# A hybrid decoder layer on 8 cores: the sums of squares of x from its transposed copy in place of a load by tokens

## The chip, the cores and the metric

The kernel runs on all 8 cores of one Trainium2 chip. Its time is the device time of the slowest core in microseconds (us). Each core has TensorE (PE; its weight loads are shown as PEld), VectorE (DVE), ScalarE (ACT), GpSimd (POOL) and SyncE (SP), which here only issues transfers. The eight cores run the same program on their own data and don't talk to each other.

## The reference

One layer of a decoder with two token mixers side by side. With 512 tokens of 1024 features:

```
h    = RMSNorm(x)                      # x * rsqrt(mean(x^2) + 1e-6) * g, one mean for each token
proj = h @ w_in                        # q,k,v of attention; q,k,v,o of mLSTM; i,f; two gates
A    = block-sparse causal attention(rope(q), rope(k), v) @ w_branch_attn
M    = (RMSNorm(mLSTM(silu(conv(q)), silu(conv(k)), v, i, f)) * sigmoid(o)) @ w_branch_mlstm
x    = x + (sigmoid(g_a) * A + sigmoid(g_m) * M) @ w_out
x    = x + ConvGLU(RMSNorm(x))         # up to 2 x 2816, causal conv of width 3, SiLU gate, down
out  = RMSNorm(x)
```

The change concerns the first line: the mean of the squares of x over the 1024 features of each token.

## The kernel before

Each core owns 64 tokens and computes everything that they need: keys and values of the whole window of 512 tokens, and all the rest for its own 64 (66 or 69 with the tokens ahead that the convolutions want). The window of x is held transposed, features on the partitions: `x_win` has 8 parts of 128 features x 512 tokens (`KT` = 8). The norm's factor for a token, `rstd`, isn't applied to x but later, to the products.

Products are made in three parts. ScalarE rounds an operand to its upper half (`split_hi`, L627, for weights; L642 for x, which also multiplies by g), VectorE or GpSimd subtracts that to get the lower half (L525 and L610 for weights, L915 for x), and TensorE adds hi x hi, lo x hi and hi x lo. The weights come in 66 blocks of 1 MB (`load(n)`, L533 to L540), loaded by SyncE in a fixed order into slots; a slot is loaded again when the block in it has been used.

TensorE follows the list `ORDER`. It begins with 32 steps ("kv", 0) to ("kv", 31): eight each for the values and keys of mLSTM (VM, KM) and the keys and values of attention (KA, VA), four for the first weight block of a product and four for the second. So steps 0 to 3 use block 0, which is loaded and split in four pieces (L544 to L546, L648, L921), steps 4 to 7 block 1, steps 8 to 11 block 2. Small products stand between: the product for the gates i and f after step 3 (L1395), the spread of `rstd` over the partitions after step 8 (L1408), the gates' sum and the product QM after step 9. VM's banks are evicted by ScalarE with `rstd` as the factor (L680).

How `rstd` comes about:

- SyncE loads x a second time, by tokens (`xt`, L552 and L553, four transfers of 512 KB), after blocks 1 and 2. Ahead of these it has issued x_win's parts 0 to 3 in one transfer each, and parts 4 to 7 in one of 1 MB (L547).
- ScalarE squares the core's own tokens (`x_own`, L653), then the four parts of `xt`; each square adds up its row (`accum_out`), so a token's sum of squares falls into one column of `ss` (L657). Then it takes the root (L659, `root_ready`) and makes the upper half of block 3.
- VectorE works on the angles of the rotary embedding from L884 on (160 columns each, lines L895 to L905, every operation waiting for the one before), waits for `root_ready`, and turns `root` into `rstd` with one Newton step (`newton`, L870 to L877). Behind that, in the same program, stand the lower halves of block 2 and block 3.
- GpSimd has the setup, a cast of the mask, then the casts of the own tokens' h (L601, L602), and its share of the lower halves from block 4 on.
- SyncE waits for `root_ready` before it loads `valid_s` (L559), and block 6 stands behind that. `valid_s` lies in the region that `xt` used.

Of the kernel before, what the change touches and what calls it, by code (L numbers as in the profile page):

```python
# [22 lines left out]
P = 128  # L23
# [15 lines left out]
WIN = SEQ  # L39
# [27 lines left out]
LEAD, LATE_LEAD = 4, 6  # L67

# [129 lines left out]
def plan_banks():  # L198
# [19 lines left out]
    for item in ORDER:  # L218
        name = item[0]
        attended |= name == "BA"  # L220
        if name == "kv":
# [42 lines left out]
def build(nc, xT, x_tok, x_own_in, params, g_final, w_if, key_mask, valid, w, out):  # L264
    plan = plan_banks()
    ctx = ExitStack()
    with ctx:
# [33 lines left out]
        xt = place("xt", [P, NT, D], F32, at_a)  # L301
# [77 lines left out]
        seed_i = small("seed_i", [NQ, MH], I32)  # L379
        ss, root, var, rstd, newt = (small(n, [P, NP_]) for n in ("ss", "root", "var", "rstd", "newt"))  # L380
# [46 lines left out]
        x_loaded = [sem(f"x_loaded{c}") for c in range(KC + 1)]  # L427
        xt_loaded, xown_loaded, gf_loaded, x2_moved = [sem(f"xt_loaded{t}") for t in range(NT)], sem("xown_loaded"), sem("gf_loaded"), sem("x2_moved")
# [101 lines left out]
        def _(sp):  # L530
# [16 lines left out]
            sp.dma_start(x_win[:, KC:KT, :], xT[:, KC:KT, :]).then_inc(x_loaded[KC], 16)  # L547
# [4 lines left out]
            for t in range(NT):  # L552
                sp.dma_start(xt[:, t, :], x_tok[:, t, :]).then_inc(xt_loaded[t], 16)  # L553
# [27 lines left out]
        def _(pool):  # L581
# [3 lines left out]
            pool.memset(ones_r[:, :], 1.0)  # L585
            pool.memset(eps[:, :], EPS).then_inc(eps_ready, 1)
# [7 lines left out]
                                    base=Q0 - (NT - 1) * P, pattern=[[1, NQ]], channel_multiplier=-1))  # L594
            pool.wait_ge(mask_loaded, 16)
# [18 lines left out]
        def _(act):  # L614
# [23 lines left out]
            for k in range(KT):  # L638
                if k <= KC:

                    act.wait_ge(x_loaded[k], 16)
# [11 lines left out]
            act.activation(x_own[:, :], x_own[:, :], ACT.Square, accum_out=ss[0:NQ, NT:NT + 1])  # L653
            split_hi(2)
            for t in range(NT):
                act.wait_ge(xt_loaded[t], 16)
                ins = act.activation(xt[:, t, :], xt[:, t, :], ACT.Square, accum_out=ss[:, t:t + 1])  # L657
            link(ins)
# [630 lines left out]
        def _(pe):  # L1289
# [94 lines left out]
            for item in ORDER:  # L1384
# [12 lines left out]
                if name == "gates":  # L1397

                    wait_bank(pe, tag)
                    wait_freed(pe, ("gates_if",))  # L1400
                    pe.matmul(B(tag)[0:N_IF, :], par[:, PAR_SUM:PAR_SUM + N_IF], gate_parts[:, :], start=True,
                              stop=True).then_inc(fullsem(tag), 1)
                if name == "rstd":
# [224 lines left out]
```

## Time and profile before

| what | value |
|---|---|
| time, median of 3 runs | 291.3 us (289.96 to 291.31) |
| the profiled execution's own time | 290.51 us |
| its span, slowest core (core 2) | 289.0 us |
| spans of the eight cores | 285.2 to 289.0 us |
| TensorE busy | 270.1 us, 93% |
| VectorE, ScalarE, GpSimd busy | 200.3, 180.9, 86.7 us |
| moved by transfers | 72.29 MB, mean 250 GB/s |
| slowest chain: TensorE, VectorE, transfers | 60%, 15%, 11% of the span |

The span is from the first to the last instruction of a core; the time of the execution also has what lies around it. "Busy" is a sum over the whole span and says nothing about which wait ends last in a stretch, so what a change in the first 45 us is worth is read from the timelines of that stretch. In a timeline row the first number is the start, the second the duration, and the bracket at the end gives how long the engine had been idle and what released it.

### The profile page before, as it was taken

The numbers are of one execution on the slowest core, as the hardware profiler recorded it, in microseconds if no ns is written. First come the engines' busy times: TensorE is split into PE (matmuls) and PEld (weight loads), VectorE is DVE, ScalarE is ACT, GpSimd is POOL, SyncE is SP. The second block draws the span as 40 slices with busy tenths as digits, with TensorE's granted clock in tenths as the row PEclk, the third lists the DMA queues.
The fourth block names the chain that finished last, engine by engine and source line by source line (L and its number), as shares of the span: only waits on it lengthen the run. The fifth ranks groups of instructions, "written<-read, shape, count | busy, mean of one in ns | idle before, by whom it ended". The sixth has DMA issues, their size and how long they took to land.

```text
span 289.0 us, 4501 instructions; the slowest of 8 cores (285.2 to 289.0 us)
## 1 busy us (share of the span) xinstructions
PE 270.1 (93%) x1327; PEld 180.3 (62%) x1327; DVE 200.3 (69%) x355; ACT 180.9 (63%) x261; POOL 86.7 (30%) x46
## 2 busy tenths in 40 slices
PE   4698989999899989999999999999999999999990
PEld 4484865787578868778655685656566665663320
DVE  0567785988867477555659899866699996675503
ACT  2547689546243586726589878438999699735401
POOL 1000008059006000784230002864400438950000
PEclk9699999999869999999999999999999999999997
DMA  6999991277820421199499999999999999999931
GB/s 89 278 310 361 308 341 35 122 277 214 296 87 0 145 86 62 29 310 312 168 315 291 336 333 337 297 378 335 330 331 330 386 330 323 339 337 344 341 126 36
DMA packets 11830, 72.29 MB, mean 250 GB/s; under 512 B 1365, under 2 KB 1621, under 8 KB 3743
## 3 DMA queue, kind: packets, MB, share of 16 engines
q1 hardware_dynamic: 11583, 71.73, 75.5%
q10 hardware_dynamic: 224, 0.28, 0.3%
q8 instruction: 11, 0.18, 0.3%
q14 instruction: 12, 0.10, 0.1%
HBM read 71.48 MB, written 0.26 MB: 248 GB/s over the span
## 4 chain that ended last, share of the span: by engine, by line
PE 60%; DVE 15%; DMA 11%; issue 6%; SPq 3%; ACT 3%; DVEq 1%; ACTq 0%
PE ps L1321 12%; PE ps L1316 12%; PE ps L1317 12%; DMA w_slot<-w 11%; PE ps L1291 5%; PE ps L1292 5%; PE ps L1293 5%; DVE w_lo L525 2%; PE ps L1328 2%; DVE cacc L1049 2%; SPq L546 2%; ACT ps L708 1%; PE ps L1502 1%; PE ps L1488 1%; PE ps L1443 1%
## 5 line engine op out<-in xcount | busy, mean ns | idle before, releaser
L610 POOL TENSOR_TENSOR w_lo<-w_slot,w_hi 128x1024 fp32r<-128x1024 f32 x30 | 83.1, 2801 | 128.8 <-ACT w_hi L627 128.8
L627 ACT ACTIVATE w_hi<-w_slot 128x2048 fp32r<-128x2048 f32 x51 | 96.3, 1917 | 26.8 <-DMA w_slot<-w 15.0
L525 DVE TENSOR_TENSOR w_lo<-w_slot,w_hi 128x2048 fp32r<-128x2048 f32 x36 | 83.1, 2331 | 4.7 <-ACT w_hi L627 2.5
L1316 PE MATMUL ps<-w_hi,h_hi 128*66 128x512 f32 x136 | 53.9, 397 | 0.1
L1317 PE MATMUL ps<-w_lo,h_hi 128*66 128x512 f32 x136 | 53.6, 394 | 0.0
L1321 PE MATMUL ps<-w_hi,h_lo 128*66 128x512 f32 x136 | 37.0, 394 | 0.0
L1291 PE MATMUL ps<-hT_hi,w_hi 128*128 128x512 f32 x64 | 26.7, 417 | 1.2 <-DVE w_lo L525 1.2
L1316 PEld LDWEIGHTS ps<-w_hi,h_hi 128*66 128x66 f32 x136 | 18.6, 136 | 12.7 <-issue 1.4
L1292 PE MATMUL ps<-hT_lo,w_hi 128*128 128x512 f32 x64 | 26.4, 412 | 0.0
L1321 PEld LDWEIGHTS ps<-w_hi,h_lo 128*66 128x66 f32 x136 | 18.4, 137 | 12.6
L1293 PE MATMUL ps<-hT_hi,w_lo 128*128 128x512 f32 x64 | 26.2, 410 | 0.0
L1248 DVE SCALAR_TENSOR_TENSOR cv<-ps,par,cv 128x64 f32<-128x64 f32 x88 | 18.9, 277 | 10.2 <-ACT cv L822 8.9
L1317 PEld LDWEIGHTS ps<-w_lo,h_hi 128*66 128x66 f32 x136 | 18.6, 137 | 11.5
L1291 PE MATMUL ps<-w_hi,hT_hi 128*128 128x512 f32 x48 | 19.4, 405 | 2.2 <-DVE w_lo L525 1.3
L1544 PE MATMUL ps<-w_slot,glu 128*64 128x512 f32 x88 | 19.8, 596 | 0.3 <-DMA w_slot<-w 0.3
L1292 PE MATMUL ps<-w_lo,hT_hi 128*128 128x512 f32 x48 | 18.8, 392 | 0.0
L1293 PE MATMUL ps<-w_hi,hT_lo 128*128 128x512 f32 x48 | 18.7, 390 | 0.0
L822 ACT ACTIVATE cv<-ps,par 128x64 f32<-128x64 f32 x44 | 10.2, 316 | 11.9 <-DVE glu L1257 11.9
L1291 PEld LDWEIGHTS ps<-hT_hi,w_hi 128*128 128x128 f32 x64 | 12.8, 200 | 4.5 <-issue 1.6
L1293 PEld LDWEIGHTS ps<-hT_hi,w_lo 128*128 128x128 f32 x64 | 12.7, 199 | 2.9
L1292 PEld LDWEIGHTS ps<-hT_lo,w_hi 128*128 128x128 f32 x64 | 12.8, 199 | 2.8
L1544 PEld LDWEIGHTS ps<-w_slot,glu 128*64 128x64 f32 x88 | 6.0, 136 | 11.5 <-issue 11.3
(258 smaller groups left out, 376.7 us busy)
## 6 DMA issues: line engine op xcount, KB each, us to landing
w_slot<-w SPq DMA_DIRECT2D x62, 1024.0 KB, 14.6
xt<-x_tok SPq DMA_DIRECT2D x4, 512.0 KB, 16.5
x_win<-xT SPq DMA_DIRECT2D x4, 256.0 KB, 7.3
w_slot<-w SPq DMA_DIRECT2D x4, 256.0 KB, 8.1
x_win<-xT SPq DMA_DIRECT2D x1, 1024.0 KB, 10.4
x_own<-x_own SPq DMA_DIRECT2D x1, 264.0 KB
x<-x_own SPq DMA_DIRECT2D x1, 264.0 KB
gF<-g_final SPq DMA_DIRECT2D x2, 128.0 KB, 11.4
```

What stands on the lines that cost most here:

```text
L525: eng.tensor_tensor(lo(n), raw(n), hi(n).bitcast(F32), ALU.subtract).then_inc(done, 1)
L610: ins = pool.tensor_tensor(lo(n)[:, cols], raw(n)[:, cols], hi(n)[:, cols].bitcast(F32), ALU.subtract)
L627: act.activation(hi(n), raw(n), ACT.Copy).then_inc(hi_ready, 1)
L822: ins = act.activation(cv[:, u % 2, t, :], T(tag, 4, NQ)[:, t, HALO:], ACT.Copy, scale=par[:, c:c + 1])
L1248: ins = dve.scalar_tensor_tensor(cv[:, u % 2, t, :], T(tag, 4, NQ)[:, t, HALO - sh:NQ - sh], par[:, c:c + 1], cv[:, u % 2, t, :], ALU.mult ...
L1291: pe.matmul(dst, l_hi, r_hi, start=start, stop=False)
L1292: pe.matmul(dst, l_hi, r_lo, start=False, stop=False)
L1293: return pe.matmul(dst, l_lo, r_hi, start=False, stop=stop)
L1316: pe.matmul(dst, hi(k), wh[:, k, :], start=first and k == 0, stop=False)
L1317: pe.matmul(dst, hi(k), wl[:, k, :], start=False, stop=False)
L1321: ins = pe.matmul(dst, lo(k), wh[:, k, :], start=False, stop=last and k == KC - 1)
L1544: ins = pe.matmul(B(("DN",))[OWN * n:OWN * n + OWN, :], glu[:, 2 * c + j, :], wv[:, 2 * j + n, :], start=c == 0 and j == 0, stop=c == NU - ...
```

## The change

The transfers of x by tokens go. In their place:

- ScalarE squares the eight parts of `x_win` into `sq` (128 features x 512 tokens each), after the square of `x_own` and ahead of block 2's upper half.
- GpSimd adds the eight parts of `sq` into the first, seven additions of 128x512, each waiting for the one before.
- TensorE sums that over the 128 partitions: eight products with a column of ones, 64 tokens each, placed between steps 6 and 7 (`SUMS_AT` = 6). They go to bank 6.
- ScalarE copies the four columns of sums to `ss` and goes on to the root as before.
- The second half of `x_win` is loaded by four transfers of 256 KB in place of one of 1 MB, each with its own semaphore, and ScalarE waits for each.

```diff
@@ -65,6 +65,7 @@
 OUT_SPLIT = 320
 UP_BANKS = 6, 7, 0, 1
 LEAD, LATE_LEAD = 4, 6
+SUMS_AT = 6
 
 
 PAR_G1, PAR_G2, PAR_MG = 0, KT, 2 * KT
@@ -218,6 +219,8 @@
     for item in ORDER:
         name = item[0]
         attended |= name == "BA"
+        if item == ("kv", SUMS_AT):
+            use(("sums",), 6)
         if name == "kv":
             done = item[1] == SUBS - 1
             if item[1] % 8 < 4:
@@ -298,7 +301,7 @@
 
 
         at_a = region(2 * SLOT)
-        xt = place("xt", [P, NT, D], F32, at_a)
+        sq = place("sq", [P, KT, WIN], F32, at_a)
         rows = place("rows", [MH, 6, WIN], F32, at_a)
         valid_s = place("valid_s", [MH, WIN], F32, at_a + 6 * WIN * 4)
         pen = place("pen", [MH, WIN], F32, at_a + 7 * WIN * 4)
@@ -377,6 +380,7 @@
         gcol, expm = small("gcol", [P, NT, MH]), small("expm", [NQ, MH])
         den, dinv, ssm = small("den", [NQ, 2]), small("dinv", [NQ, 2]), small("ssm", [NQ, MH])
         seed_i = small("seed_i", [NQ, MH], I32)
+        ones_m = small("ones_m", [P, 1])
         ss, root, var, rstd, newt = (small(n, [P, NP_]) for n in ("ss", "root", "var", "rstd", "newt"))
         half_rstd, q_scale = small("half_rstd", [NQ, 1]), small("q_scale", [NQ, 1])
         nrm = small("nrm", [P, 8, 4])
@@ -424,8 +428,9 @@
         bank_full = [sem(f"bank_full{b}") for b in range(8)]
         bank_free = [sem(f"bank_free{b}") for b in range(8)]
         w_loaded = [sem(f"w_loaded{s}") for s in range(len(slots))]
-        x_loaded = [sem(f"x_loaded{c}") for c in range(KC + 1)]
-        xt_loaded, xown_loaded, gf_loaded, x2_moved = [sem(f"xt_loaded{t}") for t in range(NT)], sem("xown_loaded"), sem("gf_loaded"), sem("x2_moved")
+        x_loaded = [sem(f"x_loaded{k}") for k in range(KT)]
+        sq_ready, sums_ready, xown_loaded, gf_loaded, x2_moved = (
+            sem("sq_ready"), sem("sums_ready"), sem("xown_loaded"), sem("gf_loaded"), sem("x2_moved"))
         par_loaded, wif_loaded, mask_loaded, valid_loaded = (
             sem("par_loaded"), sem("wif_loaded"), sem("mask_loaded"), sem("valid_loaded"))
         eps_ready, ident_ready, masks_ready, rowc_ready = (
@@ -544,13 +549,12 @@
                 sp.dma_start(x_win[:, k, :], xT[:, k, :]).then_inc(x_loaded[k], 16)
                 part = slice(k * BW, (k + 1) * BW)
                 sp.dma_start(raw(0)[:, part], w[0][:, part]).then_inc(w0_loaded[k], 16)
-            sp.dma_start(x_win[:, KC:KT, :], xT[:, KC:KT, :]).then_inc(x_loaded[KC], 16)
+            for k in range(KC, KT):
+                sp.dma_start(x_win[:, k, :], xT[:, k, :]).then_inc(x_loaded[k], 16)
             sp.dma_start(wif[:, :, :], w_if).then_inc(wif_loaded, 16)
             load(1)
             sp.dma_start(x_own[:, :], x_own_in).then_inc(xown_loaded, 16)
             load(2)
-            for t in range(NT):
-                sp.dma_start(xt[:, t, :], x_tok[:, t, :]).then_inc(xt_loaded[t], 16)
             sp.dma_start(mask_f[:, :], key_mask).then_inc(mask_loaded, 16)
             for n in range(3, len(LOADS)):
                 if n == n_base + 1:
@@ -583,6 +587,7 @@
             link = steps.link
             link(pool.memset(ss[:, :], 1.0))
             pool.memset(ones_r[:, :], 1.0)
+            pool.memset(ones_m[:, :], 1.0)
             pool.memset(eps[:, :], EPS).then_inc(eps_ready, 1)
             link(pool.memset(ident[:, :], 0.0))
             pool.affine_select(out=ident[:, :], in_=ident[:, :], compare_op=ALU.not_equal, fill=1.0, base=0,
@@ -592,6 +597,13 @@
 
             link(pool.affine_select(out=mask_st[:, :], in_=mask_st[:, :], compare_op=ALU.is_ge, fill=NEG,
                                     base=Q0 - (NT - 1) * P, pattern=[[1, NQ]], channel_multiplier=-1))
+
+            for k in range(1, KT):
+                pool.wait_ge(sq_ready, k + 1)
+                ins = pool.tensor_tensor(sq[:, 0, :], sq[:, 0, :], sq[:, k, :], ALU.add)
+                if k < KT - 1:
+                    link(ins)
+            ins.then_inc(sums_ready, 1)
             pool.wait_ge(mask_loaded, 16)
             pool.tensor_copy(mask_b[:, :], mask_f[:, :]).then_inc(masks_ready, 1)
             pool.wait_ge(valid_loaded, 16)
@@ -636,9 +648,7 @@
 
             act.wait_ge(par_loaded, 16)
             for k in range(KT):
-                if k <= KC:
-
-                    act.wait_ge(x_loaded[k], 16)
+                act.wait_ge(x_loaded[k], 16)
                 act.activation(hT_hi[:, k, :], x_win[:, k, :], ACT.Copy, scale=par[:, PAR_G1 + k:PAR_G1 + k + 1]).then_inc(
                     h_hi_ready, 1)
                 if k < KC:
@@ -651,11 +661,13 @@
             act.wait_ge(eps_ready, 1)
             act.wait_ge(xown_loaded, 16)
             act.activation(x_own[:, :], x_own[:, :], ACT.Square, accum_out=ss[0:NQ, NT:NT + 1])
+            for k in range(KT):
+                act.activation(sq[:, k, :], x_win[:, k, :], ACT.Square).then_inc(sq_ready, 1)
             split_hi(2)
-            for t in range(NT):
-                act.wait_ge(xt_loaded[t], 16)
-                ins = act.activation(xt[:, t, :], xt[:, t, :], ACT.Square, accum_out=ss[:, t:t + 1])
-            link(ins)
+
+            wait_full(act, ("sums",))
+            link(act.copy(ss[:, 0:NT], B(("sums",))[:, 0:NT]))
+            act.nop().then_inc(freesem(("sums",)), 1)
             act.activation(root[:, :], ss[:, :], ACT.Sqrt, scale=1.0 / D, bias=eps[:, :]).then_inc(root_ready, 1)
             for n in range(3, LEAD):
                 split_hi(n)
@@ -1400,6 +1412,17 @@
                     wait_freed(pe, ("gates_if",))
                     pe.matmul(B(tag)[0:N_IF, :], par[:, PAR_SUM:PAR_SUM + N_IF], gate_parts[:, :], start=True,
                               stop=True).then_inc(fullsem(tag), 1)
+                if item == ("kv", SUMS_AT):
+
+                    tag = ("sums",)
+                    wait_bank(pe, tag)
+                    pe.wait_ge(sums_ready, 1)
+                    for t in range(NT):
+                        for at in range(0, P, OWN):
+                            c = t * P + at
+                            ins = pe.matmul(B(tag)[at:at + OWN, t:t + 1], sq[:, 0, c:c + OWN], ones_m[:, :],
+                                            start=t == 0, stop=t == NT - 1)
+                    ins.then_inc(fullsem(tag), 1)
                 if name == "rstd":
 
                     wait_bank(pe, tag)
@@ -1608,7 +1631,6 @@
         seen = (k == q) | ((k <= q) & (k >= pad))
         feeds.append({
             "xT": np.ascontiguousarray(x_win.T.reshape(KT, P, WIN).transpose(1, 0, 2)),
-            "x_tok": np.ascontiguousarray(x_win.reshape(NT, P, D).transpose(1, 0, 2)),
             "x_own": np.ascontiguousarray(x_win[Q0:]),
             "params": np.concatenate((params[:, :PAR_POS], p_win.astype(np.int32).reshape(NT + 1, P).T.copy().view(f32),
                                       params[:, PAR_INV:]), 1),
```

What moves on ScalarE, from the second half of x on. In these rows w_hi_47 is block 1's upper half, w_hi_48 block 2's, w_hi_49 block 3's. Before:

```order
11 L642 ACTIVATE hT_hi<-x_win,par 128x512 x3
12 L627 ACTIVATE w_hi_47<-w_slot_141 128x2048 [waits w_loaded1]
13 L653 ACTIVATE x_own,ss<-x_own 66x1024 [waits eps_ready,xown_loaded]
14 L627 ACTIVATE w_hi_48<-w_slot_142 128x2048 [waits w_loaded2]
15 L657 ACTIVATE xt,ss<-xt 128x1024 [waits xt_loaded0]
16 L657 ACTIVATE xt,ss<-xt 128x1024 [waits xt_loaded1]
17 L657 ACTIVATE xt,ss<-xt 128x1024 [waits xt_loaded2]
18 L657 ACTIVATE xt,ss<-xt 128x1024 [waits xt_loaded3]
19 L659 ACTIVATE root<-ss,eps 128x5 [waits act_step]
20 L627 ACTIVATE w_hi_49<-w_slot_143 128x2048 [waits w_loaded3]
```

and now:

```order
13 L652 ACTIVATE hT_hi<-x_win,par 128x512 [waits x_loaded7]
14 L639 ACTIVATE w_hi_47<-w_slot_142 128x2048 [waits w_loaded1]
15 L663 ACTIVATE x_own,ss<-x_own 66x1024 [waits eps_ready,xown_loaded]
16 L665 ACTIVATE sq<-x_win 128x512 x8
17 L639 ACTIVATE w_hi_48<-w_slot_143 128x2048 [waits w_loaded2]
18 L669 COPY ss<-ps 128x4 [waits bank_full6]
19 L670 NO_OP [waits act_step]
20 L671 ACTIVATE root<-ss,eps 128x5
21 L639 ACTIVATE w_hi_49<-w_slot_144 128x2048 [waits w_loaded3]
```

Block 2's upper half stood ahead of the squares and now stands behind them; the wait for four loads is a wait for bank 6, which TensorE fills.

What moves on TensorE, around the end of step 6. Before (the second L1291 row is the first product of step 7):

```order
62 L1291 MATMUL ps<-w_hi_47,hT_hi 128x512
63 L1292 MATMUL ps<-w_lo_153,hT_hi 128x512
64 L1293 MATMUL ps<-w_hi_47,hT_lo 128x512
65 L1291 MATMUL ps<-w_hi_47,hT_hi 128x512 [waits lo_ready]
66 L1292 MATMUL ps<-w_lo_153,hT_hi 128x512
```

and now:

```order
62 L1303 MATMUL ps<-w_hi_47,hT_hi 128x512
63 L1304 MATMUL ps<-w_lo_154,hT_hi 128x512
64 L1305 MATMUL ps<-w_hi_47,hT_lo 128x512
65 L1423 MATMUL ps<-ones_m,sq 64x1 [waits sums_ready]
66 L1423 MATMUL ps<-ones_m,sq 64x1 x7
67 L1303 MATMUL ps<-w_hi_47,hT_hi 128x512 [waits lo_ready]
68 L1304 MATMUL ps<-w_lo_154,hT_hi 128x512
```

The eight small products, with a wait for GpSimd's last addition, stand in front of step 7. VectorE's order is as it was.

## Rows read from the trace of the kernel before

**Rows 1.** The slowest core: its span and mean granted clock.

```profile
core 2: 289.0 us, clock 0.970
```

**Rows 2.** TensorE's timeline, core 2: first and last of steps 4-7, step 8, a stop.

```profile
27.11 0.47 PE L1291 MATMUL ps<-w_hi,hT_hi 128*128 128x512 f32 x1 [1.31 <-DVE w_lo L525]
37.95 0.39 PE L1293 MATMUL ps<-w_hi,hT_lo 128*128 128x512 f32 x1
39.51 0.47 PE L1291 MATMUL ps<-hT_hi,w_hi 128*128 128x512 f32 x1 [1.17 <-DVE w_lo L525]
77.56 0.19 PE L1476 MATMUL ps<-ident,nm 4*66 4x4 f32 x1 [1.03 <-ACT osig L767]
```

**Rows 3.** VectorE's timeline, core 2: angles, var, block 2, L904 again, L966.

```profile
26.77 0.24 DVE L933 TENSOR_SCALAR trig<-trig 128x160 f32<-128x160 f32 x1
33.88 0.73 DVE L904 TENSOR_TENSOR trig<-trig 128x160 f32<-128x160 f32 x1
35.22 0.17 DVE L872 TENSOR_SCALAR var<-ss 128x5 f32<-128x5 f32 x1 [0.27 <-DVE trig L905]
37.07 2.29 DVE L525 TENSOR_TENSOR w_lo<-w_slot,w_hi 128x2048 fp32r<-128x2048 f32 x1 [0.17 <-DVE q_scale L942]
39.97 0.33 DVE L904 TENSOR_TENSOR trig<-trig 128x160 f32<-128x160 f32 x1
48.81 1.61 DVE L966 TENSOR_TENSOR rows<-rows,valid_s 4x512 f32<-4x512 f32 x1 [0.17 <-DVE rows L961]
```

**Rows 4.** ScalarE's timeline, core 2: x, blocks 1 and 2, own square, root.

```profile
18.58 2.57 ACT L642 ACTIVATE hT_hi<-x_win,par 128x512 fp32r<-128x512 f32 x4 [2.56 <-DMA x_win<-xT]
22.54 1.91 ACT L627 ACTIVATE w_hi<-w_slot 128x2048 fp32r<-128x2048 f32 x1 [1.40 <-DMA w_slot<-w]
25.34 0.18 ACT L653 ACTIVATION_READ_ACCUMULATOR x_own<-x_own 66x1 f32 x1
26.64 1.92 ACT L627 ACTIVATE w_hi<-w_slot 128x2048 fp32r<-128x2048 f32 x1 [1.12 <-DMA w_slot<-w]
33.69 0.30 ACT L659 ACTIVATE root<-ss,eps 128x5 f32<-128x5 f32 x1
```

**Rows 5.** SyncE's issues; then a window (last columns: clock, DMA share, GB/s).

```profile
9.46 1.35 SPq L540 DMA_DIRECT2D w_slot<-w  x1
12.48 2.75 SPq L553 DMA_DIRECT2D xt<-x_tok  x4
...
20.00:30.00 10.00, 8.69 (x47) 5.70 (x46) 7.68 (x17) 7.48 (x9) 0.00 (x0) 1.00 1.01 333
```

**Rows 6.** GpSimd's timeline, core 2; then L610's group (busy us, mean ns).

```profile
2.33 0.24 POOL L593 TENSOR_SCALAR_AFFINE_SELECT mask_st<-mask_st 128x66 f32<-128x66 f32 x1 [0.19 <-POOL mask_st L591]
33.82 0.61 POOL L596 CAST mask_b<-mask_f 66x512 bf16<-66x512 f32 x1 [31.24 <-DMA mask_f<-key_mask]
43.23 0.61 POOL L598 TENSOR_SCALAR pen<-valid_s 4x512 f32<-4x512 f32 x1 [8.81 <-DMA valid_s<-valid]
45.11 4.77 POOL L610 TENSOR_TENSOR w_lo<-w_slot,w_hi 128x1024 fp32r<-128x1024 f32 x2
...
L610 POOL TENSOR_TENSOR w_lo<-w_slot,w_hi 128x1024 fp32r<-128x1024 f32 x30 | 83.1, 2801 | 128.8 <-ACT w_hi L627 128.8
```

**Rows 7.** The chain: 8 passes of L1488, 4 passes of L1552.

```profile
116.26 0.84 PE ps L1488 x8
...
283.50 0.59 PE ps L1552 x4
```

**Rows 8.** Core 7: step 4 and two windows; core 2: one window.

```profile
27.18 0.47 PE L1291 MATMUL ps<-w_hi,hT_hi 128*128 128x512 f32 x1 [1.87 <-DVE w_lo L525]
...
27.00:30.00 3.00, 2.82 (x8) 2.28 (x9) 2.10 (x8) 2.49 (x3) 0.00 (x0) 0.66 1.04 316
30.00:33.00 3.00, 3.00 (x12) 2.36 (x11) 2.16 (x9) 2.31 (x4) 0.00 (x0) 0.77 0.99 289
...
78.00:81.00 3.00, 3.00 (x8) 2.35 (x9) 2.69 (x4) 0.20 (x2) 0.00 (x0) 0.50 0.90 292
```

More of the change, by code:

```diff
@@ L261, in split_12bit, with build @@
     return out
-def build(nc, xT, x_tok, x_own_in, params, g_final, w_if, key_mask, valid, w, out):
+def build(nc, xT, x_own_in, params, g_final, w_if, key_mask, valid, w, out):
     plan = plan_banks()
```

## The prediction, made before the changed kernel was run

> **What bounds the kernel now.** I read the cores first: the slowest core spans 289.0 us, and the profiled execution took 290.5 us, so 1.5 us lie around the span [rows 1]. The median of the runs shown is 291.3 us, 0.8 us above that execution; the sum below is made against 290.5. Then TensorE's timeline on that core. After the opening it runs nearly without a gap; its stops are 1.31 us ahead of step 4 (27.11), 1.17 us ahead of step 8 (39.51) and 1.03 us at 77.56 [rows 2]. What delays TensorE before 77 us has next to nothing behind it that could take it up, so I treat a delay at step 8 as a delay of the end.
>
> So the question is what releases step 8. It waits for the lower half of weight block 2, which VectorE makes from 37.07 on. VectorE's program stands in this order: angles, root, Newton steps, block 2. The angles end at 34.95, 0.27 ahead of var at 35.22, though the root was ready at 33.99 [rows 3, 4]. VectorE's own angle work binds the root today, by some 1.2 us; the loads of x by tokens do not. Block 2's upper half is in place at 28.56 [rows 4], long before.
>
> **The loads.** Four transfers of 512 KB go: 2.1 MB, at 333 GB/s 6.3 us of a busy queue [rows 5]. Who would gain? Step 4 waits for block 1, which was issued at 9.46, while the first token load was issued at 12.48 behind block 2 [rows 5]. The upper halves start as the blocks land, block 1's at 22.54 and block 2's at 26.64 [rows 4], in the order of issue; so I take it that block 1 is not brought forward. Block 3 and the later ones land up to 6 us earlier, but no stop of TensorE hangs on them. Gain on the path: 0. The four pieces of the second half of x bring hT_hi forward by at most the 2.56 us that ScalarE waited for them [rows 4]; TensorE then still stops for block 1, so this is worth 0 too. They add three issues of some 0.7 us (four took 2.75 [rows 5]) ahead of block 1's; those stay under transfers already queued. If they did not, block 1 would be later by up to 2 us; that is in the upper end of the range.
>
> **The new chain to the root.** On ScalarE the squares stand after the square of x_own, which ends at 25.52. The scaled copies of 512 columns come every 0.64 us (four in 2.57) [rows 4]; I take 0.62 for a plain square, so the second is ready at 26.8 and the eighth at 30.5. Block 2's upper half now stands behind them, 30.5 to 32.4; nobody wants it before 41.8. GpSimd then adds seven times. Its two-input operation on 128x1024 takes 2.38 us undisturbed (two in 4.77) [rows 6], so 1.19 for 512 columns. Each add but the first waits for the one before; such a step leaves 0.19 us [rows 6].
>
> VectorE works on angles in the same stretch, and rows show that the two disturb each other: the two-input operation L904 took 0.73 us at 33.88, beside a GpSimd cast that ran until 34.43, and 0.33 us at 39.97, alone; L966 took 1.61 us beside a GpSimd operation [rows 3, 6]. The delay fits VectorE waiting for GpSimd's end. GpSimd is held too: its mean over 30 is 2.80 [rows 6]. So between two adds I let one angle operation of 0.33 us pass in place of 0.19. Adds: 7 x 1.19 + 6 x 0.33 = 10.3 us, from 26.9 to **37.2**. VectorE has 20 angle operations from 26.77, nine of them with two inputs; seven of these are pushed to the gaps, and it ends near 39.3, just ahead of the root below.
>
> TensorE finishes step 6 at 35.4 (steps 4 to 7 take 11.0 us for 48 products, 0.229 each [rows 2]; 36 of them, and 0.1 for the end). The wait stands in front of step 7, so step 7 and all behind it is held: **1.9 us idle**. Then come 8 products of one column in 16 passes. Their price is bounded by 0.105 us a pass (8 in 0.84) and 0.147 (4 in 0.59) [rows 7]: 1.7 to 2.4 us; I take 1.7, since these load half as many columns as either. Sums ready 39.0. ScalarE's copy, taken like the root as 0.30, a step of 0.15, the root 0.30 [rows 4]: root ready at 39.85 against 33.99, **5.9 us later**. From var to block 2 takes 1.85 us (35.22 to 37.07), block 2 itself 2.29, TensorE 0.15 after it [rows 2, 3]: step 8 starts at 44.2 against 39.5. That is **+4.7 us**. Seen from TensorE: idle 1.9, sums 1.7, step 7 until 41.8, idle 2.4, less the old idle of 1.2. Bounds: with adds undisturbed (7 x 1.19 + 6 x 0.1 = 8.9) all comes 1.4 us earlier, +3.3; with adds of half GpSimd's mean of 2.80 [rows 6] and 2.4 for the sums it is +6.9.
>
> **Behind the waits.** ScalarE's wait for the sums has the root, block 3's upper half (then 39.9 to 41.8; VectorE wants it at 45.6) and the four evictions of VM behind it, which end near 44.2; step 9 wants their banks at 47. Sync has valid_s waiting for the root, and block 6 behind it, whose slot comes free with step 7 at 41.8, later than the root; that load moves with TensorE. GpSimd's cast of the mask moves from 33.8 to 37.2; it is used after step 15. Its other casts and its first lower half wait for valid_s, which was there at 43.2 behind the queue [rows 6]; now the queue is empty, and they start about when they did. That can give something back: L966 may fall clear of the GpSimd operation, saving 0.9 us in VectorE's chain that makes TensorE wait 1.03 at 77.56. I take half, **-0.4**.
>
> **TensorE's clock.** On core 7 an idle of 1.87 us ahead of step 4 was followed by a granted clock of 0.66 and 0.77 in two stretches of 3 us: (0.34 + 0.23) x 3 = 1.7 us lost [rows 8]. On core 2 after 1.31 us none was lost, while after the short stop at 77.56 it was at 0.50, the 1.2 GHz level [rows 8]. The new idles of 1.9 and 2.4 us, with one-column products beside them, are of the longer kind. The price is 0 to 1.7 us, per core; for the slowest of eight I take **+0.7**.
>
> Sum: 290.5 + 4.7 - 0.4 + 0.7 = **295.5 us**, 1.4% over the median of 291.3.
>
> **Rivals.**
> (a) The forecast: the chain through GpSimd's adds holds step 7, then step 8. 0.53; its own range is 294.3 (no clock, 0.9 given back) to 297.7 (+6.9).
> (b) The adds run undisturbed and the clock holds: +3.3 less 0.4, 293.4 us, or 292.7 where the passes, with their single column, cost 1.0 in place of 1.7. For it: GpSimd's two operations at 45.11 came at 2.38 each though VectorE was busy [rows 6]. Against: VectorE's two-input work lies in the same stretch. 0.15; a fifth of it may be measured within 0.5% of no change.
> (c) VectorE's one-input angle operations are held by GpSimd too. Then one of any kind passes per add, 13 of 20 remain at 37.2, at 0.39 us a piece (20 in 7.8 us net): angles end at 42.3, after the root. Step 8 starts at 46.9: +7.3, or 290.5 + 7.3 - 0.4 + 0.7 = 298.1 us. Against: those with two inputs are the ones whose rows are long. 0.12. The Trainium skill (SBUF — State Buffer, section "Who interferes with whom") says that copies, casts and tensor_scalar can take a two-port mode in which either engine fully blocks the other for the whole instruction, and that an operation with two SBUF inputs contends with GpSimd's reads. The second half of that agrees with L904 and L966; for the first half no row here decides, and by it the time would be that of (c).
> (d) The clock stays low twice on the slowest core: 3.4 us, 298.2. 0.10.
> (e) The other side: the token loads shared the queue with block 1 and held it back. If all 6.3 us stood ahead of it, steps 4 to 8 would move forward by that, and 4.3 would be lost again: 290.5 - 6.3 + 4.3 = 288.5 us. It decides where block 1 lands more than 4.3 us before 22.5. Against: it was issued 3 us ahead of them, and block 2, issued between, landed by 26.64. 0.05.
> The remaining 0.05 is no change, if something between 77 and 289 us takes up the delay.
>
> **How the numbers follow.** A measurement of this kernel can tell about 0.5%, 1.5 us, from no change. Slower by more: (a), most of (b), (c), (d): 0.87. Within: the rest of (b) and the remainder, 0.08. Faster: (e), 0.05. The range reaches from just under (b), 292.4, to just past (c) and (d), 298.8.
>
> **What would show it.** GpSimd: seven adds from about 27 to 37 at a pitch near 1.5 us; a pitch of 1.3 speaks for (b). TensorE: an idle ahead of the sums (1.9) and ahead of step 8 (2.4), step 8 at 44 on core 2. ScalarE's root about 40. VectorE: angles ending before the root's end; after it is (c). Block 1's upper half near 22.5; at 18 it is (e). The prediction is wrong if step 8 starts as before, or if it starts late and the end does not move.

## The result, and the profile after

The changed kernel takes 299.9 us (median of 6 runs, 299.0 to 300.8), the kernel before 291.3 us on the same chip (6 runs, 289.96 to 292.61): **1.030 times as long, 95% interval 1.026 to 1.034**, or 8.6 us. The profiled execution took 299.0 us, 8.5 more than that of before. The forecast was 295.5 and the range ended at 298.8; the sign was right, the size wrong. What happened is the mechanism of rival (c), with more lost to TensorE's clock than was allowed for.

The fastest and the slowest core of the changed kernel:

```profile
core 5: 292.8 us, clock 0.985
core 6: 297.4 us, clock 0.976
```

The fastest of these eight is slower than the slowest of before [rows 1], so no single core explains the result. All rows of after are from core 6. First the timeline of GpSimd, the first two and the last two of seven additions:

```profile
27.64 1.32 POOL L603 TENSOR_TENSOR sq<-sq 128x512 f32<-128x512 f32 x1 [25.02 <-ACT sq L665]
29.16 1.28 POOL L603 TENSOR_TENSOR sq<-sq 128x512 f32<-128x512 f32 x1 [0.20 <-ACT sq L665]
...
35.20 1.30 POOL L603 TENSOR_TENSOR sq<-sq 128x512 f32<-128x512 f32 x1 [0.20 <-POOL sq L603]
36.70 1.28 POOL L603 TENSOR_TENSOR sq<-sq 128x512 f32<-128x512 f32 x1 [0.20 <-POOL sq L603]
```

The pitch is the 1.5 us that was predicted. Now VectorE's timeline in the same stretch, the part that [rows 3] show as operations of 0.24 and 0.33 us:

```profile
27.58 0.24 DVE L945 TENSOR_SCALAR trig<-trig 128x160 f32<-128x160 f32 x1
27.93 1.22 DVE L946 TENSOR_TENSOR trig<-trig 128x160 f32<-128x160 f32 x1
29.25 1.29 DVE L945 TENSOR_SCALAR trig<-trig 128x160 f32<-128x160 f32 x1
30.66 1.46 DVE L946 TENSOR_TENSOR trig<-trig 128x160 f32<-128x160 f32 x1
32.22 1.28 DVE L907 TENSOR_SCALAR trig<-trig 128x160 f32<-128x160 f32 x1
33.61 0.24 DVE L908 TENSOR_SCALAR trig<-trig 128x160 f32<-128x160 f32 x1
33.96 1.22 DVE L909 TENSOR_TENSOR trig<-trig 128x160 f32<-128x160 f32 x1
35.29 1.40 DVE L910 TENSOR_TENSOR trig<-trig 128x160 f32<-128x160 f32 x1
36.79 1.30 DVE L907 TENSOR_SCALAR trig<-trig 128x160 f32<-128x160 f32 x1
38.19 0.46 DVE L908 TENSOR_SCALAR trig<-trig 128x160 f32<-128x160 f32 x1
38.76 0.32 DVE L909 TENSOR_TENSOR trig<-trig 128x160 f32<-128x160 f32 x1
...
42.31 0.24 DVE L917 TENSOR_SCALAR trig<-trig 128x160 f32<-128x160 f32 x1
42.82 0.25 DVE L884 TENSOR_SCALAR var<-ss 128x5 f32<-128x5 f32 x1 [0.27 <-DVE trig L917]
...
45.08 2.29 DVE L530 TENSOR_TENSOR w_lo<-w_slot,w_hi 128x2048 fp32r<-128x2048 f32 x1 [0.17 <-DVE q_scale L954]
```

Read the ends against GpSimd's: the operation of 27.93 ends at 29.15, an addition ended at 28.96 and the next began at 29.16; the operation of 35.29 ends at 36.69, the addition beside it at 36.50 and the next began at 36.70. Each addition holds one angle operation until about its own end, whether that has one input (TENSOR_SCALAR, 0.24 alone, 1.28 to 1.30 here) or two (0.33 alone, 1.22 to 1.46). Only an operation that begins together with an addition gets by: the one of 33.61 takes 0.24, and the addition that begins with it is the longest of the seven (1.39). On all eight cores of this run 56 angle operations are held, seven on each, and the 15 others that stand beside the additions all begin within 0.01 us of one. When the last addition and the cast of the mask behind it (37.93 to 38.55) are over, the durations are those of before. Now ScalarE's timeline:

```profile
23.36 1.91 ACT L639 ACTIVATE w_hi<-w_slot 128x2048 fp32r<-128x2048 f32 x1 [4.59 <-DMA w_slot<-w]
...
40.03 0.16 ACT L669 COPY ss<-ps 128x4 f32<-128x4 f32 x1 [7.61 <-PE ps L1423]
40.36 0.30 ACT L671 ACTIVATE root<-ss,eps 128x5 f32<-128x5 f32 x1 [0.17 <-ACT ss L669]
```

The root is ready at 40.66, and var comes 2.2 us after it: the bracket of var names the angles, as before [rows 3]. So VectorE's own work still binds, only seven microseconds later. TensorE's timeline (first of step 4, the sums, step 7, first of step 8, the product that stood at 77.56 before):

```profile
27.92 0.76 PE L1303 MATMUL ps<-w_hi,hT_hi 128*128 128x512 f32 x1 [3.49 <-DVE w_lo L530]
...
39.29 0.63 PE L1423 MATMUL ps<-ones_m,sq 128*64 128x1 f32 x16
39.85 0.50 PE L1303 MATMUL ps<-w_hi,hT_hi 128*128 128x512 f32 x1
...
47.51 0.56 PE L1303 MATMUL ps<-hT_hi,w_hi 128*128 128x512 f32 x1 [4.62 <-DVE w_lo L530]
...
86.23 0.16 PE L1499 MATMUL ps<-ident,nm 4*66 4x4 f32 x1 [0.56 <-ACT osig L779]
```

Step 8 starts 8.0 us later than in [rows 2], behind one stop of 4.62 us. On this core the sums don't wait for the additions; of the eight only core 5 waits for long, 1.73 us. Windows of this core (columns as in [rows 5], the granted clock is the third from the end) show what the stops did:

```profile
27.00:30.00 3.00, 2.08 (x5) 1.72 (x6) 2.79 (x4) 3.00 (x7) 2.16 (x2) 0.55 1.01 382
30.00:33.00 3.00, 3.00 (x8) 2.32 (x8) 2.78 (x3) 2.41 (x3) 2.59 (x3) 0.50 0.86 341
...
48.00:51.00 3.00, 3.00 (x9) 2.35 (x8) 2.63 (x3) 1.23 (x1) 1.62 (x1) 0.50 0.00 0
```

Since runs shift by where the loads land, the sums below are made from the mean over the eight cores of each run's profiled execution. Runs were made on several chips, each beside the kernel before on the same chip, and the ratio is against that one; the other columns come from one execution each (us; "late stop" is the start of the product that stood at 77.56 before, "rest" what follows it):

| kernel | root ends | var | step 8 | spread of rstd | late stop | rest | span | ratio of times |
|---|---|---|---|---|---|---|---|---|
| before | 34.6 | 35.0 | 39.3 | 42.1 | 77.2 | 209.9 | 287.1 | 1 |
| after | 39.0 | 42.2 | 46.7 | 51.3 | 85.6 | 209.3 | 294.8 | 1.030 |
| no additions | 39.5 | 39.6 | 44.1 | 47.3 | 82.7 | 210.1 | 292.8 | 1.016 |
| additions, nobody waits | 32.5 | 43.1 | 47.4 | 52.1 | 86.5 | 210.2 | 296.6 | 1.031 |
| block 2 first | 39.3 | 45.4 | 41.4 | 46.9 | 86.0 | 210.8 | 296.8 | 1.028 |
| before, block 2 first | 34.6 | 36.7 | 38.1 | 40.8 | 77.5 | 209.8 | 287.2 | 0.998 |
| TensorE adds all parts | 40.1 | 40.2 | 50.0 | 52.7 | 87.1 | 211.3 | 298.3 | 1.031 |
| before, four loads | 34.9 | 35.4 | 40.2 | 43.1 | 77.8 | 211.5 | 289.3 | 0.997 |
| fillers ahead of step 8 | 38.6 | 41.4 | 46.0 | 48.8 | 83.1 | 210.8 | 294.0 | 1.017 |
| before + additions (second) | 34.6 | 42.3 | 46.9 | | 86.2 | 209.0 | 295.2 | 1.032 |
| before + short additions | 34.7 | 36.5 | 40.8 | 44.4 | 79.2 | 209.8 | 288.9 | 1.010 |
| no additions, sums earlier | 35.1 | 35.4 | 40.2 | 43.0 | 77.3 | 209.8 | 287.1 | 1.001 |

(One record of the spread is missing in the run that has a blank.) Before to after, in this table: var comes 7.2 us later, step 8 another 0.2, the way from step 8 to the spread of rstd takes 4.6 in place of 2.8 (+1.7), from there to the late stop 0.8 less, the rest 0.6 less. Together 7.7 us.

What lies between the spread and the late stop is VectorE's. Its timeline, core 6 of the changed kernel:

```profile
53.77 0.69 DVE L1051 TENSOR_TENSOR gate_parts<-ps,rstdF 128x512 f32<-128x512 f32 x1 [2.56 <-ACT rstdF L740]
...
58.39 0.68 DVE L978 TENSOR_TENSOR rows<-rows,valid_s 4x512 f32<-4x512 f32 x1 [0.17 <-DVE rows L973]
...
84.70 0.68 DVE L1070 SCALAR_TENSOR_TENSOR kmT<-ps,cacc 128x512 f32<-128x512 f32 x1
```

From gate_parts to this second kmT VectorE has one wait of length, 2.3 us for a product that itself uses gate_parts; otherwise the rows follow each other with gaps of 0.1 to 0.3 us, and the late product is released just behind. The mean of that stretch, from start to start, is 31.7 us before and 30.9 after, and gate_parts itself moves from 44.0 to 53.1. Of the 0.8 less, 0.5 is L978, which is L966 of before: 0.68 in place of 1.61 on the cores shown [rows 3], 0.68 in place of 1.20 on the mean. The other 0.3 is in VectorE's two lower halves of the stretch, 4.6 in place of 4.8.

### The profile page after: what moved, and what is told of

It reads as the page before. It is cut to its first block, busy times and chain, and to the rows that moved or that the text cites. A ratio compares the mean times of both kernels' runs of the same rounds, so it can differ in the third digit from the quotient of the medians.

```text
span 297.4 us, 4557 instructions; the slowest of 8 cores (292.8 to 297.4 us)
## 1 busy us (share of the span) xinstructions
PE 272.7 (92%) x1343; PEld 181.4 (61%) x1343; DVE 208.5 (70%) x355; ACT 181.0 (61%) x262; POOL 95.4 (32%) x54
## 4 chain that ended last, share of the span: by engine, by line
PE 52%; DVE 21%; DMA 11%; issue 7%; ACT 4%; SPq 2%; DVEq 1%; ACTq 0%
DMA w_slot<-w 11%; PE ps L1333 9%; PE ps L1328 9%; PE ps L1329 9%; PE ps L1567 7%; DVE w_lo L530 4%; PE ps L1303 4%; PE ps L1304 4%; PE ps L1305 4%; DVE cacc L1061 2%; PE ps L1340 2%; ACT ps L720 1%; PE ps L1525 1%; PE ps L1511 1%; PE ps L1466 1%
## 5 line engine op out<-in xcount | busy, mean ns | idle before, releaser
L530 DVE TENSOR_TENSOR w_lo<-w_slot,w_hi 128x2048 fp32r<-128x2048 f32 x36 | 84.8, 2380 | 7.6 <-ACT w_hi L639 5.4
L1303 PE MATMUL ps<-hT_hi,w_hi 128*128 128x512 f32 x64 | 26.1, 408 | 5.0 <-DVE w_lo L530 4.6
L1303 PE MATMUL ps<-w_hi,hT_hi 128*128 128x512 f32 x48 | 20.8, 434 | 4.4 <-DVE w_lo L530 3.5
L1304 PE MATMUL ps<-w_lo,hT_hi 128*128 128x512 f32 x48 | 20.1, 418 | 0.0
L1305 PE MATMUL ps<-w_hi,hT_lo 128*128 128x512 f32 x48 | 19.8, 413 | 0.0
L603 POOL TENSOR_TENSOR sq<-sq 128x512 f32<-128x512 f32 x7 | 9.1, 1303 | 26.2 <-ACT sq L665 25.4
L1303 PEld LDWEIGHTS ps<-w_hi,hT_hi 128*128 128x128 f32 x48 | 9.7, 203 | 7.6 <-issue 5.6
```

Source lines behind the costliest of these rows:

```text
L530: eng.tensor_tensor(lo(n), raw(n), hi(n).bitcast(F32), ALU.subtract).then_inc(done, 1)
L1303: pe.matmul(dst, l_hi, r_hi, start=start, stop=False)
L1304: pe.matmul(dst, l_hi, r_lo, start=False, stop=False)
L1305: return pe.matmul(dst, l_lo, r_hi, start=False, stop=stop)
```

## The experiments

The theory after the first look: the additions hold VectorE's chained small operations, one per addition, and VectorE's angle work, not the new way of the sums, sets step 8. The rival: the root's new way (squares, additions, sums between steps 6 and 7) is what costs.

**The additions taken out.** GpSimd only waits for the squares and signals.

```diff
-            for k in range(1, KT):
-                pool.wait_ge(sq_ready, k + 1)
-                ins = pool.tensor_tensor(sq[:, 0, :], sq[:, 0, :], sq[:, k, :], ALU.add)
-                if k < KT - 1:
-                    link(ins)
-            ins.then_inc(sums_ready, 1)
+            pool.wait_ge(sq_ready, KT)
+            pool.nop().then_inc(sums_ready, 1)
```

> The changed kernel without GpSimd's seven additions (the sums are those of part 0 of the squares alone; the wait for all eight squares stays). Lock theory (GpSimd's additions hold VectorE's angle operations of every kind, and that sets step 8): the angle operations go back to 0.24 and 0.33 us each and end near 35 us, the root is ready near 37 to 39 because TensorE reaches the sums only after step 6, step 8 starts near 42 to 43, and the time falls from 299.9 to some 294 to 295 us. Rival, that GpSimd's additions cost nothing and the place of the sums in TensorE's order does it all: step 8 stays at 46 to 47 and the time at 299 to 300 us.

Measured: 1.016 [1.009, 1.023]. About half of the loss is gone. The angles are no longer late, and now the root is what VectorE waits for: it ends at 39.5, var follows 0.1 later. It ends there although nothing is added, because the sums stand behind step 6 and TensorE isn't through it sooner: on none of the eight cores do they wait there. Part of the delay is this execution's own, as block 1's upper half began at 23.2 on the mean (22.2 before). So the additions were the outermost of two delays.

**The additions run, but nobody on the way to the root waits for them.** The root is taken from constant sums, TensorE's sums go; only valid_s, VectorE's first operation on the gates' rows (it stands behind gate_parts) and GpSimd's own later work stay behind the additions.

```diff
-            link(pool.memset(ss[:, :], 1.0))
+            link(pool.memset(ss[:, :], 1024.0))
...
-            wait_full(act, ("sums",))
-            link(act.copy(ss[:, 0:NT], B(("sums",))[:, 0:NT]))
-            act.nop().then_inc(freesem(("sums",)), 1)
```

> The changed kernel with squares and additions in place, but without TensorE's sums and ScalarE's copy: the root is taken from constant sums, so nothing on the way to the root waits for the additions. Lock theory: the angles still end near 42 to 43 us, step 8 starts at 46.5 to 47.5 as in the changed kernel, and the time stays within 1 us of 299.9. Rival, that the longer chain to the root (squares, additions, sums, copy) does it: the root is ready by 31 us, step 8 starts near 39.5, and the time comes back to 291 to 292 us.

Measured: 1.031 [1.024, 1.037], as slow as the change itself. ScalarE's and VectorE's timelines, core 6:

```profile
31.72 0.28 ACT L667 ACTIVATE root<-ss,eps 128x5 f32<-128x5 f32 x1
```

```profile
36.65 1.22 DVE L905 TENSOR_TENSOR trig<-trig 128x160 f32<-128x160 f32 x1
...
42.53 0.17 DVE L880 TENSOR_SCALAR var<-ss 128x5 f32<-128x5 f32 x1 [0.27 <-DVE trig L913]
```

The root is ready 10.5 us ahead of var and doesn't help. The new way to the root costs nothing that can be seen as long as the additions run beside the angles.

**The additions alone, on the kernel before.** The loads by tokens and the old root stay; GpSimd adds a spare buffer seven times after the square of x_own, and nothing reads it.

```diff
+        spare = place("spare", [P, 2, WIN], F32, at_a + 2 * SLOT)
...
+            link(pool.memset(spare[:, :, :], 1.0))
+            pool.wait_ge(hown_sq, 1)
+            for k in range(1, KT):
+                link(pool.tensor_tensor(spare[:, 0, :], spare[:, 0, :], spare[:, 1, :], ALU.add))
```

> The kernel before, whole, plus seven GpSimd additions of 128x512 on spare data from the end of the own square on (about 25.5 us); nothing waits for them. Lock theory, with VectorE's program as what bounds 27 to 77 us: VectorE's angle operations stretch to about 1.3 us each beside them, var starts 6 to 7 us later than in the kernel before (near 42), TensorE's stop at 77 us moves to about 84, and the time is 2.2 to 2.8% over before. If the additions only mattered through the sums that TensorE and ScalarE wait for, it is within 0.3% of before.

> The kernel before with seven additions of 128x512 on a spare buffer, once more, for an interval and beside the short ones. Theory (the additions alone, through VectorE, make the change's loss): var near 42.1, TensorE's stop at 77 us of before at 86, 1.022 to 1.034 of the kernel before. Rival (the change's loss needs the new way of the sums to the root): 1.00 to 1.01.

The first time it took 302.2 us against 294.3 (medians; no interval was had), the second time 1.032 [1.024, 1.040] of the kernel before. Seven instructions whose results nobody reads, 11 us of an idle engine, are enough for a loss as large as the change's. Their timeline on core 2, and two of VectorE's beside them:

```profile
21.27 10.99 POOL L599 TENSOR_TENSOR spare<-spare 128x512 f32<-128x512 f32 x7 [17.63 <-ACT x_own L658]
```

```profile
25.35 1.25 DVE L938 TENSOR_SCALAR trig<-trig 128x160 f32<-128x160 f32 x1
26.71 1.41 DVE L939 TENSOR_TENSOR trig<-trig 128x160 f32<-128x160 f32 x1
```

**The same with additions of a quarter the size**, 128x128 (`spare[:, 0, 0:P]`).

> The kernel before with seven additions by GpSimd, each waiting for the one before, as in the earlier run with additions of 128x512 on a spare buffer, but of 128x128 (a quarter of the columns); nothing reads them. Theory 1 (a VectorE operation waits for the end of the GpSimd operation beside it, and one passes per addition): an addition of a quarter the size takes near 0.5 us with its gap of 0.2, so VectorE's angle operations come every 0.7 us instead of 0.39, seven times: var 2 us later than in the kernel before (near 37.0, mean of the cores, against 42.1 with the long additions), the time 1.005 to 1.012 of the kernel before. Theory 2 (each GpSimd instruction, or the semaphores between them, costs VectorE a fixed amount whatever its size): var near 42, the time near 1.027.

Measured: 1.010 [1.003, 1.018]; var 1.5 us later than before, not 7.3. VectorE's and GpSimd's timelines on core 2:

```profile
24.97 0.50 DVE L938 TENSOR_SCALAR trig<-trig 128x160 f32<-128x160 f32 x1
25.57 0.58 DVE L939 TENSOR_TENSOR trig<-trig 128x160 f32<-128x160 f32 x1
```

```profile
23.84 5.14 POOL L599 TENSOR_TENSOR spare<-spare 128x128 f32<-128x128 f32 x7 [20.20 <-ACT x_own L658]
```

The number of instructions is the same, so the delay goes by their duration.

**No additions, and the sums earlier.** To the first experiment comes one line.

```diff
-SUMS_AT = 6
+SUMS_AT = 5
```

> The changed kernel without GpSimd's additions (the sums are those of part 0 of the squares only, so the norm's factor is another), and with TensorE's products with the column of ones ahead of step 5 in place of step 7. Theory (what remained of the loss without the additions, 1.6%, is the root's wait for TensorE to get through steps 4 to 6): root about 33 to 34 instead of 39.5, var near 35.5, step 8 near 40.5 instead of 44.1, the time 1.000 to 1.007 of the kernel before. Rival (the remainder comes from elsewhere: the four loads, the squares on ScalarE, the lower clock in steps 4 to 6): the time stays near 1.016 though var comes at 35.5.

Measured: 1.001 [0.997, 1.004]. The expectation names the place wrongly: 5 puts the sums between steps 5 and 6, one step earlier than the change, and the root ended at 35.1, not at 33 to 34. It was early enough: var is back where it was before. So the squares on ScalarE, the four loads, the sums on TensorE and the missing loads by tokens together cost and bring nothing that can be measured, and the 1.6% of the first experiment was the root's wait for the place of the sums.

**Block 2's lower half ahead of the last angles**, in the changed kernel and in the one before. If a late step 8 sets the end, this must bring the end forward.

```diff
-            reduce_angles(((a_lo, c1), (a_hi, c2), (a_hi, c1)))
+            reduce_angles(((a_lo, c1),))
+            split_lo(2)
+            reduce_angles(((a_hi, c2), (a_hi, c1)))
...
-            split_lo(2)
             angles(0.0, a_lo)
```

> The changed kernel with VectorE's lower half of block 2 moved ahead of the last two thirds of the angle reduction, so it stands before the wait for the root. If the delay is only that block 2 stands behind the root and the angles on VectorE, TensorE's stop ahead of step 8 (4.6 to 6.1 us) goes almost whole, the granted clock stays up in 45 to 54 us, and the time falls to 293 to 295 us; what is left is a wait for rstd after step 8 of up to 1 us. If rstd itself is what everything else needs, the stop moves behind step 8 and the time stays over 298 us.

> The kernel before with the same move of block 2's lower half ahead of the root. The stop of 1.17 us ahead of step 8 goes; if it counts in full the time is 290 us, 0.4% under before; if VectorE's chain to TensorE's stop at 77 us takes it up, no change can be measured.

Measured: 1.028 [1.018, 1.037] in the changed kernel, though step 8 starts 5.3 us earlier; 0.998 [0.995, 1.002] in the one before. TensorE's timeline in the changed kernel with block 2 first, core 6:

```profile
46.09 2.05 PE L1432 MATMUL ps<-ident,rstd 128*128 128x128 f32 x8 [2.06 <-DVE rstd L889]
...
85.45 0.18 PE L1500 MATMUL ps<-ident,nm 4*66 4x4 f32 x1 [3.34 <-ACT osig L779]
```

The stop at step 8 is gone and stands elsewhere: ahead of the spread of rstd (2 to 3 us) and, on most cores, ahead of the late product (3.3 us). ScalarE's and VectorE's timelines, same core:

```profile
50.47 0.59 ACT L740 COPY rstdF<-ps 128x512 f32<-128x512 f32 x1
```

```profile
51.16 0.69 DVE L1052 TENSOR_TENSOR gate_parts<-ps,rstdF 128x512 f32<-128x512 f32 x1 [0.86 <-ACT rstdF L740]
```

With block 2 ahead of it var is later (45.4), and rstdF now stands behind ScalarE's evictions and an upper half, which wait for rstd. So of 4.4 us gained at the spread 1.2 are left at gate_parts (51.9 on the mean, 53.1 in the change), and these are lost behind it: gate_parts to the second kmT takes 32.5 in place of 30.9, as a lower half of VectorE, beside GpSimd's, takes 4.49 where it took 2.27 (core 6), and the operation on valid_s is back at 1.2 us:

```profile
66.41 4.49 DVE L530 TENSOR_TENSOR w_lo<-w_slot,w_hi 128x2048 fp32r<-128x2048 f32 x1
```

The end follows gate_parts and VectorE's 31 us, and not step 8.

**Products to fill the stop.** Sixteen products of the identity with itself ahead of step 8, into a bank that nobody reads.

```diff
+                if item == ("kv", 8):
+                    for _ in range(16):
+                        pe.matmul(ps[:, 5, 0:P], ident[:, :], ident[:, :], start=True, stop=True)
```

> The changed kernel with 16 products of 128x128 by 128x128 (32 passes of 0.11 us, 3.5 us) on TensorE between step 7 and the wait ahead of step 8. If the low clock after the stop of 4.6 to 6.1 us costs what the distance from step 8 to the spread of rstd says (4.6 us in place of 2.8), that distance goes back to 2.8 us and the time falls by 1 to 1.7 us against the changed kernel, to 1.024 to 1.026 of before. If the low clock comes anyway or its cost is taken up behind, it stays at 1.03.

Measured: 1.017 [1.008, 1.025], where the change has 1.030. TensorE's timeline and a window, core 6:

```profile
39.90 3.73 PE L1400 MATMUL ps<-ident 128*128 128x128 f32 x32
...
45.10 0.47 PE L1303 MATMUL ps<-hT_hi,w_hi 128*128 128x512 f32 x1 [1.47 <-DVE w_lo L530]
```

```profile
45.00:48.00 3.00, 2.90 (x13) 2.40 (x14) 2.42 (x5) 1.83 (x2) 1.02 (x1) 1.00 0.02 5
```

Behind the stop of 4.62 us the clock was at 0.50, the 1.2 GHz level; behind 1.47 us it is at 1.00, 2.4 GHz, and from step 8 to the spread are 2.9 us as before. Of the 2.4 us that the late stop gained on the changed kernel 1.7 is this; the remaining 0.7 lies in var, 0.8 earlier in this execution. Block 1's upper half began 0.35 us earlier in it; what made the rest isn't shown.

**TensorE sums all eight parts, nobody adds.** 128 passes in place of 16, and `SUMS_AT = 4`, which puts them between steps 4 and 5.

```diff
-                            ins = pe.matmul(B(tag)[at:at + OWN, t:t + 1], sq[:, 0, c:c + OWN], ones_m[:, :],
-                                            start=t == 0, stop=t == NT - 1)
+                            for k in range(KT):
+                                ins = pe.matmul(B(tag)[at:at + OWN, t:t + 1], sq[:, k, c:c + OWN], ones_m[:, :],
+                                                start=k == 0, stop=k == KT - 1)
```

> The changed kernel with no GpSimd additions: TensorE sums all eight parts of the squares itself, 64 small products in 128 passes, after step 4 in place of step 6. A pass took 0.035 us in the changed kernel (16 in 0.56), so 4.5 us of TensorE. Lock theory: VectorE's angles end near 35, the root near 36 to 37, var 5 us earlier than in the changed kernel; TensorE's steps 5 to 7 end near 43.5. If VectorE's chain from var sets the stop at 77 us, the time falls to 1.0 to 1.015 of before; if TensorE's 4.5 us count in full on top, it is 1.015 to 1.02.

Measured: 1.031 [1.025, 1.036]. var is 2 us earlier than in the change (40.2), and the loss is the same by another way. TensorE's timeline and two windows, core 6:

```profile
33.07 8.28 PE L1418 MATMUL ps<-ones_m,sq 128*64 128x1 f32 x128
41.28 0.79 PE L1297 MATMUL ps<-w_hi,hT_hi 128*128 128x512 f32 x1
```

```profile
34.00:36.00 2.00, 2.00 (x48) 2.00 (x47) 1.06 (x4) 0.00 (x0) 0.00 (x0) 1.00 0.17 70
38.00:40.00 2.00, 2.00 (x28) 2.00 (x29) 0.00 (x0) 0.00 (x0) 0.00 (x0) 0.50 0.04 8
```

The 128 passes took 8.28 us, 0.065 each on the mean, where 4.5 were expected from the 0.035 of the changed kernel. The clock fell while they ran and TensorE did nothing else: 48 passes in two microseconds at 1.00, the 2.4 GHz level, then 28 in two at 0.50. Now TensorE itself is the bound: no stop at step 8, which starts at 50.0.

**The four loads alone, on the kernel before.**

```diff
-            sp.dma_start(x_win[:, KC:KT, :], xT[:, KC:KT, :]).then_inc(x_loaded[KC], 16)
+            for k in range(KC, KT):
+                sp.dma_start(x_win[:, k, :], xT[:, k, :]).then_inc(x_loaded[k], 16)
```

> The kernel before with the second half of x in four loads, that alone. Block 1 lands when it did (ScalarE's start on it 22 to 23 us), so step 4 starts as before, and the time is within 0.3% of before; TensorE's stop ahead of step 4 grows from some 1.3 us to 2.5 to 3.5, since steps 0 to 3 and the gates' product end sooner, and the granted clock falls in steps 4 to 6 on more cores than the three of before.

Measured: 0.997 [0.993, 1.000], at the edge of a difference. hT_hi is earlier, so TensorE waits longer ahead of step 4 (1.6 to 6.6 us, before 0 to 2.6), and the clock is lower behind it; neither reaches the end by the ratio of the times. No kernel tried is clearly faster than the one before.

## Why the prediction was wrong

**The step that failed** is "VectorE has 20 angle operations from 26.77, nine of them with two inputs; seven of these are pushed to the gaps, and it ends near 39.3, just ahead of the root". It gave the one-input operations a free passage. They have none: one-input and two-input angle operations alike are held to about the end of the addition beside them, the angles end at 42.5 on core 6, after the root, and var is 7.2 us later on the mean. Rival (c) had the mechanism and its size, +7.3 at step 8 (measured +7.4), at a chance of 0.12. Its argument "against" was no argument: [rows 3, 6] show one operation beside the cast, and the one-input operations around it began before the cast or after its end. They say nothing about them. And it is not so that no row decides. In the trace of the kernel before, core 5, the same L905 begins just behind the start of the cast; VectorE's and GpSimd's timelines:

```profile
35.73 0.69 DVE L905 TENSOR_SCALAR trig<-trig 128x160 f32<-128x160 f32 x1
```

```profile
35.70 0.61 POOL L596 CAST mask_b<-mask_f 66x512 bf16<-66x512 f32 x1 [33.13 <-DMA mask_f<-key_mask]
```

This one-input operation takes 0.69 in place of 0.24 and ends 0.11 us after the cast (L904 on core 2 ended 0.18 after it). So (c) could be read before the change was run, from a core other than the slowest, and deserved the larger chance.

The rule of the Trainium skill cited there (SBUF — State Buffer, section "Who interferes with whom") is one of an exclusive lock, for both kinds of operation. The trace agrees: tensor_scalar took 0.24 us alone and 1.28 to 1.30 beside an addition, the operations with two SBUF inputs 0.33 alone and 1.22 to 1.46 beside one.

**The rest of the sum.**

- *Root-bound, +4.7.* Without the additions step 8 was 4.8 us late and the kernel 1.016, so this term was about of the right size for what lies under the angles, though by other parts. In the change the wait of 1.9 for the additions was there on one core of eight; on the others steps 4 to 6 took its place, on core 6 behind a stop of 3.49 us and until 34 at 1.2 GHz. And of the 4.8 without the additions about 1.0 is block 1, later in that execution.
- *The additions.* 1.27 to 1.39 us, gaps of 0.20, pitch 1.5: as predicted. They ended at 37.98, and 37.2 was predicted.
- *The sums, 1.7 us.* 0.56 us (39.29 to 39.85), 0.035 a pass. The bounds from [rows 7] were three to four times too high, and the value 1.0 in rival (b) nearly twice.
- *The clock, +0.7.* Too small: from step 8 to the spread 1.7 us were lost on the mean, and the fillers gave them back. A stop of 4.6 us wasn't foreseen. The forecast priced (c) and (d) as alternatives; (c) makes the stop that brings (d). Together, with (d)'s 3.4 us, they come to 300.8; 299.0 was measured.
- *valid_s and L966, -0.4.* Right in mechanism and nearly in size: L966 fell clear of GpSimd's work and gave back 0.5 on the mean; 0.3 more came from the lower halves, which the sum hadn't. Another 0.6 came back behind the late stop, which I hadn't put in the sum: before, four of the eight cores ran at a low clock behind it ([rows 2, 8] show core 2), which is 1.1 us on the mean of the eight; after the change none did.
- *The loads, 0.* Right. Block 1's upper half stands at 22.3 on the mean (22.2 before), so (e) is out, and the kernel with no additions and the sums earlier, which has none of these loads and takes 1.001, shows it for the time.
- *"I treat a delay at step 8 as a delay of the end."* Right in size for an incomplete reason. It holds while the spread of rstd, gate_parts and VectorE's 31 us move with step 8; moving step 8 alone forward by 5.3 us brought nothing.

## What to carry to other kernels

Before idle GpSimd gets work, read what VectorE does in the same microseconds: a chain of short operations from SBUF to SBUF, with one input or two, has one of them held per GpSimd instruction for nearly its whole duration, so seven additions put a chain that needed 7.8 us back by 7.2. Short GpSimd instructions do less harm (seven of 128x128 put it back by 1.5), and the harm costs nothing only where VectorE's chain has slack. Look at every core for a row where the two meet, not at the slowest alone. Where a wait's releaser is an engine's own preceding work, ask what that engine's whole program costs from there on: moving one item forward only moves the stop.

## What was unexpected

- A product of 64 tokens with one column costs 0.035 to 0.042 us a pass at 2.4 GHz (16 in 0.56, 48 in 2.00) and 0.07 at 1.2 GHz (28 in 2.00), below the passes of [rows 7]; and the clock can fall while a long row of them runs.
- VectorE's operations that read PSUM weren't held. In the kernel before, core 2, VectorE's L1047 takes 0.75 us beside GpSimd's lower halves (60.70 to 72.40, reading SBUF) and the same at 77.86, with GpSimd idle:

```profile
63.72 0.75 DVE L1047 TENSOR_SCALAR cacc<-ps,par 128x512 f32<-128x512 f32 x1
...
77.86 0.75 DVE L1047 TENSOR_SCALAR cacc<-ps,par 128x512 f32<-128x512 f32 x1 [0.18 <-DVE ps L1044]
```

- A longer stop of TensorE costs more than itself. After stops of 4.6 to 6.1 us ahead of step 8 all eight cores ran at 1.2 GHz for a part of 45 to 54 us, and from step 8 to the spread they took 4.3 to 5.1 us in place of 2.8; behind stops of 1.5 to 2.0 us (with fillers) all were at 2.4 GHz and took 2.9.
- Faster loads of x made TensorE stop longer and run slower in steps 4 to 6, and the time didn't change: the clock's loss in a stretch counts only where something waits for TensorE at its end.
